# Two experts served twice from one load of weights, and the expert rows read back by choice

## What was changed

Two places among the 32 loads are made double: `DOUBLES = (6, 18)`. In each, one set of weights serves two items, the expert's first 64 tokens and its next 64 (the rider). VectorE picks the two experts with the most tokens outside the four first places (`STATIC = 4`), from a tally that TensorE adds over the tokens, and puts them at places 6 and 18 of `order` by `exchange`. They no longer count among the extras (`covered`). `itemtab` gives the expert of each item, `loadtab` that of each load; SP reads the latter before each expert, so it waits for `items_ok` before its loop. Each engine's one loop becomes three, with `double(0)` and `double(1)` between, written out.

In the tail the rows come back on SP's queue, one transfer for each tile and choice, twelve in all, each with its own semaphore, and the gate weights are issued behind the four of the first tile.

```diff
+STATIC = 4
+DOUBLES = (6, 18)
+ND = len(DOUBLES)
+BASE = NE + ND
+RIDERS = tuple(d + k + 1 for k, d in enumerate(DOUBLES))
...
+            sp.wait_ge(items_ok, 1)
+            def loaded(i):
+                return sp.value_load(loadtab[0:1, bass.ds(lin(i, 1), 1)], min_val=0, max_val=NE - 1)
+            with sp.Fori(1, NE - 3) as j:
+                e = loaded((j, 1))
                 for s in range(2, PPI):
                     wait_used((j, 0), s)
-                    load(lin((j, 1), 1), s)
+                    load(e, s)
...
-            wait_used((n1, 0), 1)
-            sp.dma_start(wple, ...).then_inc(tail_in[0], 16)
+            wait_used((nl, 0), 1)
+            sp.wait_ge(y_dma, nl * 16 + (16 * ND + 16))
+            for t in range(NT):
+                r = ROWS[t]
+                src = yscr[...].rearrange("(p k h) n -> p k (h n)", k=TOPK, h=2)
+                for k in range(TOPK):
+                    sp.dma_start(Yg[t][0:r, k, :], src[:, k, :]).then_inc(yg[t][k], 16)
+                if t == 0:
+                    sp.dma_start(wple, ...).then_inc(tail_in[0], 16)
...
@@ GpSimd @@
-            for t in range(NT):
-                r = ROWS[t]
-                g.dma_start(Yg[t][0:r, :, :], yscr[...]).then_inc(yg[t], 16)
...
@@ ScalarE @@
+            def double(k):
+                a, b = (None, RIDERS[k] - 1), (None, RIDERS[k])
+                token_rows(b)
+                gate_sigmoid(a)
+                gate_sigmoid(b)
+                act_columns(a)
+                token_rows(item(b, 1))
+                act_e.wait_ge(lane_ps, 3 * k + 3)
+                down_rows(a)
+                act_columns(b)
+                act_e.wait_ge(piece_used, PPI * DOUBLES[k] + 6)
+                down_rows(b)
...
@@ TensorE, ahead of the first item @@
-            counts(0)
-            counts(1)
-            positions(2, 2).then_inc(pos_ps, 1)
+            for t in range(NT):
+                pe.wait_ge(mask_ok, t + 1)
+                if t == 2:
+                    counts(0)
+                    counts(1)
+                    positions(2, 2).then_inc(pos_ps, 1)
+                last = mm(ps[:, TAB_BANK, 0:NE], ones[0:ROWS[t], :], mask[0:ROWS[t], t, :], t == 0, t == NT - 1)
+            last.then_inc(tally_ps, 1)
...
@@ TensorE; rows_of is a piece without piece_used @@
+            def double(k):
+                a, b = (None, RIDERS[k] - 1), (None, RIDERS[k])
+                ld = (None, DOUBLES[k])
+                pe.wait_ge(tok_ok, a[1] + 1)
+                pe.wait_ge(sel_ok, ld[1] + 1)
+                bias(0, G_BANK)
+                wait_piece(ld, 0)
+                rows_of(ring, 0, tokT, G_BANK)
+                gather(b)
+                wait_piece(ld, 1)
+                rows_of(ring, 1, tokT, G_BANK).then_inc(lane_ps, 1)
+                tokens(b)
+                bias(0, TAB_BANK)
+                bias(1, U_BANK)
+                pe.wait_ge(tok_ok, b[1] + 1)
+                product(ld, 0, tokT_2, TAB_BANK)
+                product(ld, 1, tokT_2, TAB_BANK)
+                wait_piece(ld, 2)
+                rows_of(ring, 2, tokT, U_BANK)
+                wait_piece(ld, 3)
+                rows_of(ring, 3, tokT, U_BANK).then_inc(lane_ps, 1)
+                pe.wait_ge(g_sb, a[1] + 1)
+                bias(1, G_BANK)
+                product(ld, 2, tokT_2, G_BANK)
+                product(ld, 3, tokT_2, G_BANK)
+                pe.wait_ge(y_sb, a[1])
+                bias(2, Y_BANK)
+                pe.wait_ge(act_ok, a[1] + 1)
+                columns_of(act, ACT_BANK).then_inc(actT_ps, 1)
+                gather(item(b, 1))
+                pe.wait_ge(actT_ok, a[1] + 1)
+                wait_piece(ld, 4)
+                rows_of(ring, 4, actT, Y_BANK)
+                wait_piece(ld, 5)
+                rows_of(ring, 5, actT, Y_BANK).then_inc(lane_ps, 1)
+                pe.wait_ge(act_ok, b[1] + 1)
+                columns_of(act, ACT_BANK).then_inc(actT_ps, 1)
+                pe.wait_ge(y_sb, a[1] + 1)
+                bias(2, Y_BANK)
+                tokens(item(b, 1))
+                pe.wait_ge(actT_ok, b[1] + 1)
+                product(ld, 4, actT, Y_BANK)
+                product(ld, 5, actT, Y_BANK)
...
@@ VectorE, ahead of need @@
+            V.tensor_copy(order, iota_e)
+            link(V.scalar_tensor_tensor(score, ps[:, TAB_BANK, 0:NE], float(NE), iota_e, ALU.mult, ALU.add))
+            link(V.scalar_tensor_tensor(score, iota_e, float(STATIC), score, ALU.is_ge, ALU.mult))
+            link(V.max(out=two, in_=score))
+            link(V.max_index(out=two_i[:, :], in_max=two, in_values=score))
+            link(V.tensor_copy(two, two_i[:, :]))
...
@@ covered: two more; behind the table: two exchanges of six, and the copies @@
+            for k in range(ND):
+                exchange(DOUBLES[k], two[:, k:k + 1])
...
@@ VectorE, double @@
+                row_table(b)
+                picks(after, expert_of(after))
+                dve.wait_ge(lane_ps, 3 * k + 1)
+                V.tensor_scalar(gate, ps[:, G_BANK, :], LIMIT, None, ALU.min).then_inc(g_sb, 1)
+                token_columns(b, tokT_2)
+                dve.wait_ge(sig_ok, a[1] + 1)
+                V.tensor_tensor(gate, gate, sig, ALU.mult)
+                dve.wait_ge(lane_ps, 3 * k + 2)
+                act_rows(a, U_BANK)
+                row_numbers(a)
...
+                gate_rows(b, TAB_BANK)
...
+                act_rows(b, G_BANK)
...
@@ VectorE, combine @@
-                dve.wait_ge(yg[t], 16)
                 for k in range(TOPK):
+                    dve.wait_ge(yg[t][k], 16)
```

More of the change, by code:

```diff
@@ L170, in build @@
         tabf = cut(COLS)
+        tokT_2 = cut(GW).rearrange("p (c n s) -> p c n s", c=QC, n=2)
+        score, order, swap = cut(NE), cut(NE), cut(NE)
+        here, there = cut(NE), cut(NE)
+        two = cut(8)
+        moved = cut(4)
+        row_of = cut(1)
+        covered = cut(1)
+        loadf = cut(COLS)
         assert a <= 9216
@@ L206, in build @@
         itemtab = sb("itemtab", [1, COLS], I32)
+        loadtab = sb("loadtab", [1, COLS], I32)
+        two_i = sb("two_i", [P, 8], U32)
         cnti = sb("cnti", [1, 1], I32)
@@ L709, in _ @@
             act_e.wait_ge(items_ok, 1)
-            n1 = act_e.value_load(cnti[0:1, 0:1], min_val=NE - 1, max_val=ITEMS - 1)
-            with act_e.Fori(0, n1) as j:
+            nl = act_e.value_load(cnti[0:1, 0:1], min_val=NE - 1, max_val=NE + EXTRA - 1)
+            n1 = nl + ND
+            with act_e.Fori(0, DOUBLES[0] - 1) as j:
                 trip((j, 1))
+            double(0)
+            with act_e.Fori(DOUBLES[0], DOUBLES[1] - 1) as j:
+                trip((j, 2), (j, 1))
+            double(1)
+            with act_e.Fori(DOUBLES[1], nl) as j:
+                trip((j, 3), (j, 1))
             act_e.wait_ge(pT_ps, 1)
@@ L1017, in bias, with rows_of @@
                     mm(down(ps[:, b, :], n), sel, bparts[:, r, n * GW:(n + 1) * GW], True, False)
[L1019 to L1025, removed]
+            def rows_of(w, s, stat, b):
+                w = w[:, s, :].rearrange("p (c n) -> p c n", c=QC)
                 for c in range(QC):
@@ L1069, in _ @@
             pe.wait_ge(items_ok, 1)
-            n1 = pe.value_load(cnti[0:1, 0:1], min_val=NE - 1, max_val=ITEMS - 1)
+            nl = pe.value_load(cnti[0:1, 0:1], min_val=NE - 1, max_val=NE + EXTRA - 1)
+            n1 = nl + ND
             trip(SECOND)
-            with pe.Fori(1, n1) as j:
+            with pe.Fori(1, DOUBLES[0] - 1) as j:
                 trip((j, 1))
+            double(0)
+            with pe.Fori(DOUBLES[0], DOUBLES[1] - 1) as j:
+                trip((j, 2), (j, 1))
+            double(1)
+            with pe.Fori(DOUBLES[1], nl) as j:
+                trip((j, 3), (j, 1))
             pe.wait_ge(tail_in[2], 48)
@@ L1392, in trip, with double @@
                 token_columns(item(i, 1))
-                dve.wait_ge(yrow_free, lin(i, 1, 1))
-                V.tensor_copy(rowi[:, 0:1], rowtab[:, bass.ds(lin(i, 1), 1)]).then_inc(rowi_ok, 1)
+                row_numbers(i)
+            def double(k):
+                a, b = (None, RIDERS[k] - 1), (None, RIDERS[k])
+                after = item(b, 1)
+                row_table(b)
[8 more added lines that the diff above has]
+                row_numbers(a)
+                dve.wait_ge(act_ok, a[1] + 1)
+                dve.wait_ge(piece_used, PPI * DOUBLES[k] + 2)
+                gate_rows(b, TAB_BANK)
+                dve.wait_ge(piece_used, PPI * DOUBLES[k] + 4)
+                dve.wait_ge(actT_ps, a[1] + 1)
+                act_rows(b, G_BANK)
+                row_table(after)
+                picks(item(after, 1), expert_of(item(after, 1)))
+                token_columns(after)
+                selected(expert_of(after))
+                row_numbers(b)
@@ L1396, in _, with exchange @@
             picks(FIRST, 0)
             selected(0)
+            def exchange(place, e):
```

(44 more changed lines are left out.)

92 lines of the change are left out of this document (58 added, 34 removed).

## The program it belongs to

```python
logits = (hf @ w_r + b_r)
top_v, top_i = lax.top_k(logits, 4)
top_w = softmax(top_v)
# for each of the 32 experts:
g = min(hf @ w_gate + b_gate, 7)
u = clip(hf @ w_up + b_up, -7, 7)
y = ((u + 1) * (g * sigmoid(1.702 * g))) @ w_down + b_down
acc += combine[:, expert] * y
# after it:
x = x + (p @ w_ple_proj) * sigmoid(rmsnorm(x) @ w_ple_gate)
y_out = rmsnorm(x)
```

## The kernel as it stood

| | us |
|---|---|
| median of 3 runs | 1362.52 (1360.78 to 1362.62) |
| the profiled execution's own time | 1358.81 |
| its span | 1357.0 |
| TensorE busy in it | 1205.2 |
| VectorE busy | 308.6 |
| ScalarE busy | 180.7 |
| mean granted TensorE clock | 0.97 of full speed |

### Profiler output for the unedited kernel

How to read it: one execution, slowest core, us unless ns; L and a number is a source line. 1 busy time by engine, 2 the same in 40 slices (tenths; PEclk the granted TensorE clock), 3 DMA queues, 4 the chain that set the end, 5 groups by cost and what they waited for, 6 DMA issues and landing times.

```text
span 1357.0 us, 15632 instructions
## 1 busy us (share of the span) xinstructions
PE 1205.2 (89%) x5919; PEld 494.9 (36%) x5919; DVE 308.6 (23%) x849; ACT 180.7 (13%) x416; POOL 77.5 (6%) x146
## 2 busy tenths in 40 slices
PE   5999979989999988889888888989988898998856
PEld 4565655533333332233333232333332233333322
DVE  2333555331111111111111111111111111111153
ACT  2232432110001000000000000010000001000122
POOL 6000101000000000000000000000000000000000
PEclk9999987989999999999999999999999999999978
DMA  9560157288999999999999999999999999999941
GB/s 291 182 170 16 51 188 292 94 359 361 429 428 428 429 429 428 428 429 428 429 429 428 429 428 429 428 428 428 429 429 429 428 428 429 429 428 428 358 146 39
DMA packets 64555, 478.88 MB, mean 353 GB/s; under 512 B 9136, under 2 KB 26136, under 8 KB 38100
## 3 DMA queue, kind: packets, MB, share of 16 engines
q1 hardware_dynamic: 57968, 462.19, 82.4%
q0 software_dynamic: 4496, 16.02, 3.3%
q10 hardware_dynamic: 2068, 0.37, 0.2%
HBM read 469.32 MB, written 14.47 MB: 357 GB/s over the span
## 4 chain that ended last, share of the span: by engine, by line
DMA 57%; PE 38%; DVE 2%; ACT 1%; issue 1%; POOL 0%; SPq 0%; ACTq 0%; POOLq 0%; DVEq 0%
DMA ring<-in_w_up 55%; PE ps L752 35%; PE ps L764 1%; DMA ring<-expert_rows 1%; DMA X<-in_x_sample 0%; DMA expert_rows<-area,rowi 0%; DVE X L1438 0%; PE ps L861 0%; PE ps L863 0%; PE ps L1006 0%; PE ps L892 0%; PE ps L1088 0%; ACT H L587 0%; DVE area L1152 0%; ACT area L702 0%
## 5 line engine op out<-in xcount | busy, mean ns | idle before, releaser
L752 PE MATMUL ps<-ring,area 128*64 128x512 f32 x3232 | 728.0, 597 | 93.5 <-DMA ring<-in_w_up 77.0
L752 PEld LDWEIGHTS ps<-ring,area 128*64 128x64 f32 x3232 | 221.8, 137 | 556.4 <-issue 383.8
L1382 DVE TENSOR_SCALAR area<-ps 128x512 f32<-128x512 f32 x34 | 23.5, 692 | 429.5 <-PE ps L752 429.5
L752 PE MATMUL ps<-ring,hT 128*128 128x512 f32 (+2 forms) x320 | 109.6, 566 | 2.8 <-issue 2.3
L752 PE MATMUL ps<-H,area 128*64 128x512 f32 (+1 forms) x420 | 103.2, 609 | 2.5 <-DVE area L1356 2.5
L554 POOL DMA_INDIRECT expert_rows<-area,rowi x34 | 33.2, 977 | 979.9 <-ACT area L705 979.9
L1386 DVE TENSOR_SCALAR area<-ps 128x512 f32<-128x512 f32 x34 | 23.5, 692 | 259.7 <-PE ps L752 259.7
L752 PE MATMUL ps<-area 128*64 128x1 f32 (+6 forms) x756 | 79.0, 285 | 1.7 <-issue 1.2
L752 PE MATMUL ps<-hT,ring 128*128 128x320 f32 x256 | 74.9, 448 | 0.0
L694 ACT ACTIVATE area<-ps 128x512 f32<-128x512 f32 x35 | 20.9, 597 | 393.6 <-PE ps L752 393.6
L752 PEld LDWEIGHTS ps<-ring,hT 128*128 128x128 f32 (+1 forms) x320 | 46.4, 174 | 60.9 <-issue 57.9
(11 more groups left out here) (193 smaller groups left out, 547.8 us busy)
## 6 DMA issues: line engine op xcount, KB each, us to landing
ring<-in_w_up SPq DMA_DIRECT2D x68, 2048.0 KB, 25.8
ring<-in_w_down SPq DMA_DIRECT2D x68, 2048.0 KB, 22.6
ring<-in_w_gate SPq DMA_DIRECT2D x66, 2048.0 KB, 25.2
ring<-in_w_in SPq DMA_DIRECT2D x16, 512.0 KB, 8.6
ring<-in_w_in SPq DMA_DIRECT2D x2, 2048.0 KB, 9.5
ring<-in_w_o SPq DMA_DIRECT2D x2, 2048.0 KB, 15.6
early<-in_w_gate SPq DMA_DIRECT2D x2, 2048.0 KB, 18.9
ring<-in_w_ple_gate SPq DMA_DIRECT2D x1, 4096.0 KB, 31.6
```

Of the source, the lines that this page charges most:

```text
L752: return T.matmul(out, lhsT, rhs, start=first, stop=last)
L1382: V.tensor_scalar(gate, ps[:, G_BANK, :], LIMIT, None, ALU.min).then_inc(g_sb, 1)
```

## A guess before measuring

Weight loads were taken to bind most trips, TensorE the first ones. Doubles -42.8 us and tail -2.4 summed to -45.2, from a median of 1362.52 to 1317.3 us; range 1311 to 1329.

## On the chip

Change in run time: -3.2%.

The changed kernel takes 1317.66 us (median of 4 runs, 1316.96 to 1320.0) against 1361.65: a ratio of 0.9682, 95% interval 0.9666 to 0.9699. The forecast was 1317.3. Its profiled execution took 1320.0 with a span of 1318.2. That is 6 us more than I expected of it, so the right median doesn't yet make the terms right. Nor did the difference come out as close as the time: the forecast was 45.2 us off a median of 1362.52, the measured medians lie 44.0 apart.

A forecast was written before the change was run, and what follows sets the result against it.

The forecast's parts named there:

- The bound and the stream: Expert trips: weight loads bind most trips; 12 fewer loads at 4.97 us each take 59.6 us off the stream.
- the hole: Weight stream at each double: it stands 8.4 us because the next expert's piece 4 waits for its slot; net gain 21.4.
- The recovery: Trips after a double: TensorE, 23 us behind, catches up 3.7 a trip in some six trips.
- The double pass: TensorE's work for two items on one weight set: rider's last piece ends at 52.9 us, with one 0.2 wait for VectorE.
- Rival (b): Double pass waits inside on shared tiles or scatters: 5 us a double, time 1327.3; chance 0.11.
- (c): Only one extra pass is covered, 1347.1 us, chance 0.02; or both are missed, 1376.9 us, chance 0.01.
- (d): TensorE falls to 1.2 GHz in the double passes: slower, 1416 us at the full price; chance 0.02.
- The choice and the tables: Before and early in the first trip: picking two experts and building longer tables costs nothing, being hidden behind other work.
- my own sign: Start of the expert trips: the forecast is wrong if the first trips start later than 283.65.
- The tail: After the last down rows: gate matmuls start 3 us sooner, the second tile's transposes 2.4 sooner; total -2.4 us.
- choices at 26.7 to 30.4: Tail: the second tile's four reads land at these times after the last down-row copy, behind the gate weights.
- Rival (a): Tail: split reads pay one by one, leaving tile 0 and gate weights 7 us late; time 1326.7, chance 0.06.

The follow-up runs named there:

- x5: The changed kernel with the doubles at places 6 and 8 instead of 6 and 18: 1331.09 us, 0.9770 against before.
- x6: The changed kernel with a double's down pieces used in pairs, so slot 4 comes free sooner, slot 5 not: 1314.29 us, 0.9646 against before.
- run 23: Not a follow-up run: the verb and number in "let TensorE run 23 us behind the stream", the forecast's lag of TensorE after a double pass.
- x2: The kernel before with the new tail alone, no double passes: 1358.19 us, 0.9976 against before.
- x3: The changed kernel with the gate weights issued ahead of the last scatter again, rows still by choice on SP: 1318.02 us, 0.9683 against before.
- x4: The changed kernel with one transfer for each tile in place of four, same queue and order: 1319.97 us, 0.9699 against before.

## Afterwards

### Why the prediction was right

**The bound and the stream: right, two terms a little off.** The loads of weights were the bound and 12 fewer were the gain. But I priced a piece at 4.97 us, a trip's 29.81 through six. In the landings of the changed kernel pieces follow at 4.7 to 4.9 us, with one gap of 5.2 to 5.6 a trip. About 0.5 us of every trip is thus not the pieces'. The trace gives it to the scatter (one per trip, 34 before and after): in the kernel before each of the 21 wide gaps from 630 to 1230 ends within 0.2 us of a scatter's landing, and by an estimate the 256 KB of a scatter (128 half rows) take 0.6 us at the 428 GB/s of the windows. At 4.88 the 12 pieces are 58.6, not 59.6. The same number set the hole: the stream ran dry sooner, and it stood 14.1 - 4.9 = 9.2 and 9.1 us where I had 8.4. 58.6 - 18.3 = 40.3; the stage measured 40.25. That they meet so closely is chance: 0.01 us more a piece moves the sum by 0.1, and the gaps are read to 0.1. x5 and x6 show that the release of slots sets the hole. The recovery I had too slow: I let TensorE run 23 us behind the stream and win back 3.7 a trip, but the stream had itself stood for 9 of them, so 14 were left, and three and a half trips did it.

**The double pass: right.** 53.1 against 52.9. (I had read the 7.09 us of the earlier trace rows as two pieces with their bias. They are the 32 matmuls of the pieces alone, so a piece is nearer 3.46 and a bias 0.22, and the sum of a trip stays the same.) No wait on loads, the one wait for VectorE 0.23 us where I had 0.2 (`[0.23 <-DVE area L1500]` in the timeline at 459.85). Rival (b) is out. 192 loads with 34 scatters say that both fullest experts were covered, so (c) is out, and the granted clock was 1.00 from 447 to 501 and from 813 to 868, so (d) is.

**The choice and the tables: right.** 19.52 us on the way to the first trip, as x2's old code took, and the late clamp hidden. The first trip did start 3.5 us later than in the trace before, by my own sign a reason to doubt; 2.9 us of it are the 32 matmuls in the attention part.

**The tail: right total, wrong steps.** Two errors undid each other. I kept the last scatter's time from the trace before; it lands 2.3 us after its issue once the gate weights don't share the queues, and x3 shows that they were the reason. That should have given 4 us more. 3.3 of them are still there when the gate weights land (E + 22.2 where I had 25.5). They go in the step "choices at 26.7 to 30.4", which was too fast: the second tile's four took 7.5 us behind the weights, to 29.7, in place of 5. The windows show what held the last of them:

```profile
1266.00:1268.00 2.00, 2.00 (x4) 0.69 (x3) 1.94 (x2) 0.00 (x0) 0.00 (x0) 0.50 1.03 410
...
1270.00:1272.00 2.00, 2.00 (x5) 0.78 (x5) 0.14 (x1) 0.00 (x0) 0.00 (x0) 0.99 1.07 217
```

With the DMA engines as full as before they moved half the bytes. The third tile's reads, of 64 rows each, were in the queues by then, and they are the ones that land in the slow stretch, up to E + 33.4. I had given that tile's transfers no effect on the second's. That they are what is slow is argued; no run leaves them out. SP's issues don't account for it: four took 6.40 us behind the gate weights, but the fourth was out at E + 11.5. And "the rest is TensorE's" was wrong: ScalarE's order let the third tile in ahead of the second. The slack that I gave the third tile was counted to its own transposes, not to what was queued behind it on ScalarE.

**Rival (a)** holds in a small form: split, the first tile is complete 0.5 us later and the second 2.3 (x4), and still the second's sum is done sooner. The Trainium skill (DMA: Bandwidth & Descriptors, section Bandwidth) was right that 512 KB transfers lose against larger ones here, but by far less than the 6 us a tile that I estimated from its formula (section Anatomy of one DMA). The Trainium skill gives that formula for a single transfer issued from GpSimd; these four were issued behind each other on SP and overlapped, landing 1.3 to 1.4 us apart in the first tile.

By stages the change is worth 42.2 us where I had 45.2, nearly all of the difference in the expert stage. The median agrees with the forecast to 0.4 us, which is luck: within the runs' spread of 3 us, the median before came out 0.9 lower this time, and the two medians lie 44.0 apart.

### What to carry to other kernels

When one load is made to serve two passes, price the bytes saved and then the slots: the stream goes on only as far as slots come free, and what ends last is the last slot that both passes hold; put such passes far enough apart for the slower engine to catch up. Read a tail per tile and per engine queue: a transfer moved behind another speeds what stood beside it and delays what stands behind it, and an engine that handles tiles in a fixed order passes one tile's delay on to another. Where the total wanders by several us with work that nobody touched, compare stages cut at the same instructions, and take several profiles of the same code to learn how far each stage repeats; here the expert stage did within 0.6 us, but for one profile, and the tail within 1.

### What the hardware showed that I had not expected

An indirect scatter of 128 half rows landed 2.3 us after its issue with the queues empty, 5.8 beside the end of the gate weights, and 7.9 (median) beside the weight stream. And the granted clock in the attention part differs from run to run of the same code: 32 equal matmuls took 3.77 us at 1.00 or 6.70 in a stretch at 0.73, and over the twelve profiles the first trip's start moved by 6.2 us in all.
